# The last stage of a hybrid mLSTM, convolution and cross-attention layer: another order of its jobs, and the squares of the output added on GpSimd

## The chip, the cores and the metric

The kernel runs on the 8 cores of one Trainium2 chip as one program. Each core takes 256 tokens of the prompt and one of 8 sample sequences of 8 tokens, so 264 tokens; the cores don't talk to each other. The metric is device time in microseconds of the slowest core. The median of 3 runs of the kernel before is 788.94 us (785.73 to 789.11).

## The reference

One decoder layer: a norm, one input projection, three head groups (a matrix memory, a gated short convolution, attention into 256 memory tokens), one output projection of width 2048, a residual and a last norm. The change is about the memory attention, the output projection and the last norm:

```python
qx = q_x.reshape(B, T, XA_HEADS, XA_HEAD_DIM)
s = jnp.einsum('bthd,bshd->bhts', qx, mem_k).astype(jnp.float32) * (XA_HEAD_DIM ** -0.5)
p = jax.nn.softmax(s, axis=-1).astype(x.dtype)
y_xa = jnp.einsum('bhts,bshd->bthd', p, mem_v).reshape(B, T, XA_WIDTH) * jax.nn.silu(z_x)

y = jnp.concatenate([y_ml, y_cv, y_xa], axis=-1) @ w_out
return (x + y, C, n, m, conv_new)
```

`memory_kv` makes the 4 heads of keys and values from the normed memory tokens, and `y_prompt` and `y_sample` are `rms_norm(x + y, g_final)`. The keys and values are outputs too.

## The kernel before

All is in fp32. A product on TensorE is made of three fp32r products (`split_product`): every operand is split into a high part, a rounded copy that ScalarE (ACT) makes, and a low part, the difference, made by VectorE (DVE) or GpSimd (POOL). Everything is feature-major: 128 features on the partitions, 264 tokens along the free axis.

A list of jobs, `JOBS`, made by `plan()`, is walked by the program of every engine, each doing its part of each job in the order of the list. So each engine's queue is fixed by the list, and a semaphore wait of an instruction holds all that stands behind it on its engine. The jobs of the last stage are:

- `ft(mk, h)` and `ft(mv, i)`: memory keys of head h (24 products), memory values of two heads (48 products). `ft(qx, h)`: the queries.
- `xa_scores h`, `xa_probs h`, `xa_turn h`, `xa_out h`: scores and exponentials, the division by their sum, the transposes of the probabilities (tiles `pth`, `ptl`, `pts`), and the p-v product into a row of `y`. Below they are scores, probabilities, turn and p-v, with heads 0 to 3.
- `y_split n`: splits a part of the 16 rows of `y` into `yh` and `yl`; `Y_PARTS` says which.
- `out f half`: half of the product of `w_out` for output tile f (8 of the 16 rows of `y`, 24 products, given by `OUT_ROWS`), into PSUM bank f % 4. After the second half DVE adds the residual (`rs`), ACT squares it (`sqo`, two buffers) and scales it (`xres`).
- `final`: the sum of the squares over all features, its inverse root, the scaling and the store.

Weights come in units of 512 KB through three buffers `raw`; ACT writes the high half of a unit into one of three slots of `sth`, and DVE or POOL the low half into `stl`. `PREP[j]` says at which job a unit is split, before the job's own work; unit s is split at the job that uses unit s - 2 and needs the slot of unit s - 3 to be free. `ON_POOL` says which engine makes the low half.

PSUM has four banks for the outputs of the last stage (0 to 3) and four as a ring: group g of a job takes bank 4 + g % 4 and waits (`begin`) until group g - 4 has been read (`freed`). The groups are numbered in the order of the jobs.

## Time and profile before

| what | value |
|---|---|
| median of 3 runs | 788.94 us |
| profiled execution | 790.5 us |
| its span (core 7, the slowest) | 788.9 us |
| spans of the 8 cores | 775.2 to 788.9 us |
| TensorE matmuls busy | 747.1 us, 95% of the span |
| VectorE, ScalarE, GpSimd busy | 400.8, 316.6, 194.5 us |
| fp32 products of ones with `sqo` in line | 7, and one final |

The page is of core 7. The busy time of TensorE is what bounds the kernel over the whole span; the rows further down are of the last 100 us, on core 1, whose clock isn't lowered there, and on core 7. In a row of the timeline the first column is the start from the span's start, the second how long it took in us, and a bracket at the end is the idle time of the engine just before and who ended it.

### The profile page before, as it was taken

The numbers are of one execution on the slowest core, as the hardware profiler recorded it, in microseconds if no ns is written. First come the engines' busy times: TensorE is split into PE (matmuls) and PEld (weight loads), VectorE is DVE, ScalarE is ACT, GpSimd is POOL, SyncE is SP. The second block draws the span as 40 slices with busy tenths as digits, with TensorE's granted clock in tenths as the row PEclk, the third lists the DMA queues.
The fourth block names the chain that finished last, engine by engine and source line by source line (L and its number), as shares of the span: only waits on it lengthen the run. The fifth ranks groups of instructions, "written<-read, shape, count | busy, mean of one in ns | idle before, by whom it ended". The sixth has DMA issues, their size and how long they took to land.

```text
span 788.9 us, 13205 instructions; the slowest of 8 cores (775.2 to 788.9 us)
## 1 busy us (share of the span) xinstructions
PE 747.1 (95%) x4711; PEld 669.1 (85%) x4711; DVE 400.8 (51%) x687; ACT 316.6 (40%) x607; POOL 194.5 (25%) x102
## 2 busy tenths in 40 slices
PE   6998999998989999999999999899999999988994
PEld 5876788998988888898888889689888899878993
DVE  4555371667755544544556263654463337652423
ACT  4443452465524323434523423452234155374441
POOL 2323231200021212115332111622120035424240
PEclk8998999999989999999999999899999999999898
DMA  8312330446511312136231116622220423444441
GB/s 241 124 58 90 108 108 1 161 118 206 169 71 54 113 50 79 28 107 254 86 103 54 54 40 203 226 81 107 81 81 27 155 71 115 132 159 134 134 134 56
DMA packets 25896, 86.23 MB, mean 109 GB/s; under 512 B 3304, under 2 KB 4328, under 8 KB 25704
## 3 DMA queue, kind: packets, MB, share of 16 engines
q1 hardware_dynamic: 25384, 85.35, 33.9%
q8 instruction: 39, 0.64, 0.3%
q14 instruction: 25, 0.20, 0.1%
q10 hardware_dynamic: 448, 0.04, 0.0%
HBM read 81.12 MB, written 4.25 MB: 108 GB/s over the span
## 4 chain that ended last, share of the span: by engine, by line
PE 80%; DVE 8%; DMA 4%; issue 4%; ACT 4%; POOL 1%; DVEq 1%; ACTq 0%; POOLq 0%; SPq 0%
PE bank L586 25%; PE bank L588 23%; PE bank L587 23%; DMA raw<-w_all 3%; DVE kvl L1161 1%; ACT sth L909 1%; DMA xraw<-x_pre 1%; PE bank L580 1%; PE bank L581 1%; DVE stl L1161 1%; PE bank L572 1%; PE bank L748 1%; PE bank L773 1%; DVE yc L1343 1%; PE bank L617 0%
## 5 line engine op out<-in xcount | busy, mean ns | idle before, releaser
L512 POOL TENSOR_TENSOR xraw<-xraw,cols 128x1024 f32<-128x1024 f32 x56 | 117.8, 2105 | 376.3 <-DMA xraw<-x_pre 306.2
L586 PE MATMUL bank<-kvh,xth 128*128 128x512 f32 (+1 forms) x456 | 182.0, 399 | 7.9 <-DVE kvl L1161 7.9
L588 PE MATMUL bank<-kvh,xtl 128*128 128x512 f32 (+1 forms) x456 | 179.2, 393 | 0.0
L587 PE MATMUL bank<-kvl,xth 128*128 128x512 f32 (+1 forms) x456 | 179.1, 393 | 0.0
L586 PE MATMUL bank<-xnh,sth 128*128 128x264 f32 (+1 forms) x384 | 112.4, 293 | 1.4 <-DVE stl L1161 1.4
L588 PE MATMUL bank<-xnh,stl 128*128 128x264 f32 (+1 forms) x384 | 110.7, 288 | 0.0
L587 PE MATMUL bank<-xnl,sth 128*128 128x264 f32 (+1 forms) x384 | 110.3, 287 | 0.0
L586 PEld LDWEIGHTS bank<-kvh,xth 128*128 128x128 f32 x456 | 88.1, 193 | 25.7 <-issue 9.4
L588 PEld LDWEIGHTS bank<-kvh,xtl 128*128 128x128 f32 x456 | 87.9, 193 | 18.6
L1172 DVE TENSOR_TENSOR xtl<-xraw,xth 128x1024 fp32r<-128x1024 f32 x56 | 76.5, 1366 | 51.5 <-ACT xth L923 49.9
L587 PEld LDWEIGHTS bank<-kvl,xth 128*128 128x128 f32 x456 | 88.1, 193 | 16.3
L532 POOL TENSOR_TENSOR stl<-raw,sth 128x1024 fp32r<-128x1024 f32 x22 | 56.1, 2556 | 167.1 <-ACT sth L909 167.1
L930 ACT ACTIVATE kh<-bank,wcol 128x256 fp32r<-128x256 f32 x42 | 20.0, 475 | 178.3 <-PE bank L588 178.3
L1161 DVE TENSOR_TENSOR stl<-raw,sth 128x1024 fp32r<-128x1024 f32 x50 | 70.1, 1403 | 38.1 <-ACT sth L909 37.1
L909 ACT ACTIVATE sth<-raw 128x1024 fp32r<-128x1024 f32 x72 | 75.4, 1052 | 25.1 <-PE bank L588 21.2
L1195 DVE SCALAR_TENSOR_TENSOR kl<-bank,wcol,kh 128x256 fp32r<-128x256 f32 x42 | 20.3, 484 | 117.3 <-ACT vh L932 117.3
L586 PEld LDWEIGHTS bank<-xnh,sth 128*128 128x128 f32 x384 | 73.9, 192 | 2.5 <-issue 2.4
L587 PEld LDWEIGHTS bank<-xnl,sth 128*128 128x128 f32 x384 | 73.8, 192 | 0.1
L588 PEld LDWEIGHTS bank<-xnh,stl 128*128 128x128 f32 x384 | 73.5, 191 | 0.0
L923 ACT ACTIVATE xth<-xraw 128x1024 fp32r<-128x1024 f32 x56 | 59.2, 1056 | 11.0 <-POOL xraw L512 10.7
L586 PE MATMUL bank<-vh,kh 128*128 128x258 f32 x112 | 32.6, 291 | 7.3 <-DVE vl L1198 7.3
L586 PE MATMUL bank<-yh,sth 128*128 128x264 f32 x128 | 38.3, 300 | 1.0 <-DVE yl L1507 0.7
(370 smaller groups left out, 1364.8 us busy)
## 6 DMA issues: line engine op xcount, KB each, us to landing
raw<-w_all SPq DMA_DIRECT2D x87, 512.0 KB, 4.7
xraw<-x_pre SPq DMA_DIRECT2D x56, 512.0 KB, 3.9
xo<-x_own SPq DMA_DIRECT2D x2, 532.0 KB, 9.7
xres<-x_own SPq DMA_DIRECT2D x1, 1056.0 KB, 6.5
y_out<-rs SPq DMA_DIRECT2D x4, 264.0 KB, 2.7
c<-C_start SPq DMA_DIRECT2D x4, 258.0 KB, 5.3
C_own_out<-Cf SPq DMA_DIRECT2D x4, 258.0 KB, 2.8
C_smp_out<-c SPq DMA_DIRECT2D x4, 258.0 KB, 3.0
```

The costliest lines, as they stand in the source:

```text
L512: pool.tensor_tensor(r, r, gmain.unsqueeze(2).broadcast_to([P, KD, P]), ALU.mult).then_inc(S["x_scaled"], 1)
L532: pool.tensor_tensor(lo, raw_of(n), hi.bitcast(F32), ALU.subtract).then_inc(low_done(n)[0], 1)
L572: pe.matmul(bank[2][:, at + 16:at + 18], ssq[:, i % 4, :], ones[:, 0:2], start=True, stop=True, skip_group_check=True).then_inc(S["x_gated ...
L586: pe.matmul(out, lhs[0], rhs[0], start=first, stop=False, skip_group_check=True)
L587: pe.matmul(out, lhs[0], rhs[1], start=False, stop=False, skip_group_check=True)
L588: return pe.matmul(out, lhs[1], rhs[0], start=False, stop=last, skip_group_check=True)
L909: act.activation(halves(n)[0], raw_of(n), ACT.Copy).then_inc(S["w_high"], 1)
L923: act.activation(xth[:, p % 2], xraw[:, p % XRAW], ACT.Copy).then_inc(S["x_high"], 1)
L930: act.activation(kh[:, s, :], of[:, 0:HD], ACT.Identity, scale=wcol[:, i, h:h + 1]).then_inc(S["kv_high"], 1)
L1161: dve.tensor_tensor(lo, raw_of(n), hi.bitcast(F32), ALU.subtract).then_inc(low_done(n)[0], 1)
L1172: dve.tensor_tensor(xtl[:, p % 2], xraw[:, p % XRAW], xth[:, p % 2].bitcast(F32), ALU.subtract).then_inc(S["x_low"], 1)
L1195: dve.scalar_tensor_tensor(kl[:, s, :], of[:, 0:HD], wcol[:, i, h:h + 1], kh[:, s, :].bitcast(F32), ALU.mult, ALU.subtract).then_inc(S["kv ...
```

## The change

The jobs of the last stage are put in another order. mk 3 stands before scores 2. out(2,0) stands before scores 3 and mv 0, not behind them. Turn 2 stands before p-v 0, and p-v 1 comes before mv 1, so that two p-v products stand between the two halves of the values. out(3,0) stands before p-v 2 and 3. The second halves of output tiles 0 to 2 are cut in two: `begun` does the first four rows of `y` of each, and `out f 1` the last four. `Y_PARTS` has six parts instead of five: the rows of heads 0, 1 and of heads 2, 3 are split apart. Three weight units are split at jobs given by name. The low part of the values is made before the copy for the output, and the p-v product waits for the low part alone.

The squares: before, each `sqo` was multiplied with ones on TensorE and summed in PSUM. Now POOL adds the squares of tiles 0 to 6 in `sqa`, and TensorE multiplies `sqa` with ones once, after the last output product, and then the last square in `final`.

```diff
-             ("root", h), ft("qx", 3), ("xa_turn", 0), ("xa_probs", 1), ("xa_scores", 2), ("rows", h), ft("mk", 3), ("xa_turn", 1),
-             ("xa_probs", 2), ("xa_scores", 3), ft("mv", 0), ("xa_probs", 3), ("out", 2, 0), ("xa_out", 0), ("xa_turn", 2), ft("mv", 1),
-             ("xa_out", 1), ("xa_turn", 3), ("y_split", 2), ("xa_out", 2), ("y_split", 3), ("xa_out", 3), ("y_split", 4), ("out", 3, 0)]
+             ("root", h), ft("qx", 3), ("xa_turn", 0), ("xa_probs", 1), ft("mk", 3), ("xa_scores", 2), ("rows", h), ("xa_turn", 1),
+             ("xa_probs", 2), ("out", 2, 0), ("xa_scores", 3), ft("mv", 0), ("xa_probs", 3), ("xa_turn", 2), ("xa_out", 0), ("xa_out", 1),
+             ft("mv", 1), ("y_split", 2), ("xa_turn", 3), ("y_split", 3), ("out", 3, 0), ("y_split", 4), ("xa_out", 2), ("xa_out", 3), ("y_split", 5)]
+    jobs += [("begun", f) for f in range(3)]
...
+        at = {("mv", 1): jobs.index(ft("mk", 3)), ("mv", 3): jobs.index(("xa_out", 0)), ("w_out", 2, 1): jobs.index(("xa_out", 3))}.get(name, at)
...
+            if job[0] == "out" and job[2] == 1 and 1 <= job[1] < KD - 1:
+                f = job[1]
+                pool.wait_ge(S["out_squared"], f + 1)
+                wait(pool, S["squares_added"], f - 1)
+                pool.tensor_tensor(sqa[:, :], sqo[:, f % 2, :], sqo[:, 0, :] if f == 1 else sqa[:, :], ALU.add).then_inc(S["squares_added"], 1)
...
-                wait_freed(group_of("ft", "mv", h // 2))
+                pe.wait_ge(S["mv_low"], h // 2 + 1)
...
+                    if half == 1 and f < 3 and (k < KD // 2) != (kind == "begun"):
+                        continue
...
-                if f and half:
-                    out = begin(group_of("final")) if f == 1 else ring(group_of("final"))
-                    pe.wait_ge(S["out_squared"], f)
-                    pe.matmul(out[:, 0:N], ones[:, :], sqo[:, (f - 1) % 2, :], start=f == 1, stop=False).then_inc(S["out_summed"], 1)
+                if f == KD - 1 and half:
+                    pe.wait_ge(S["squares_added"], KD - 2)
+                    pe.matmul(begin(group_of("final"))[:, 0:N], ones[:, :], sqa[:, :], start=True, stop=False)
...
-                wait(act, S["out_summed"], f - 1)
+                if f >= 2:
+                    act.wait_ge(S["squares_added"], max(f - 2, 1))
...
+                    dve.tensor_tensor(mvl[:, :, c], halves_of, mvh[:, :, c].bitcast(F32), ALU.subtract).then_inc(S["mv_low"], 1)
                     dve.tensor_copy(mvs[:, :, c], halves_of).then_inc(S["mv_ready"], 1)
-                    dve.tensor_tensor(mvl[:, :, c], halves_of, mvh[:, :, c].bitcast(F32), ALU.subtract).then_inc(freed(gs[0]), 1)
+                    dve.wait_ge(S["mv_low"], i + 1)
+                    dve.wait_ge(S["mv_ready"], i + 1)
+                    dve.sem_inc(freed(gs[0]), 1)
```

The order on DVE from the reciprocal of head 1's sums (`rsum`) on; `stl` is the low half of a weight unit, here the second one of mv 0, `ktl` the low part of head 3's keys, `mx` the maxima of head 2's scores. Before:

```order
L1491 RECIPROCAL rsum<-sums 128x3 [waits ring3_freed,ring0_freed]
L1482 TENSOR_REDUCE mx<-bank 128x2 [waits ring3_freed,ring0_freed,ring0_filled]
L1484 TENSOR_REDUCE mx<-bank 8x1 [waits ring1_filled]
L1485 TENSOR_SCALAR mx<-mx 128x3 [waits dve_step]
L1447 TENSOR_TENSOR hb<-hb,rd 128x528
L1450 SCALAR_TENSOR_TENSOR y<-hb,gheads,sz 128x264 [waits dve_step]
L1450 SCALAR_TENSOR_TENSOR y<-hb,gheads,sz 128x264
L1161 TENSOR_TENSOR stl<-raw,sth 128x1024 [waits w_high]
L1382 TENSOR_TENSOR ktl<-bank,kth 128x256 [waits mk_high,mk_ready]
```

The same stretch of DVE now:

```order
L1510 RECIPROCAL rsum<-sums 128x3 [waits ring3_freed,ring0_freed]
L1177 TENSOR_TENSOR stl<-raw,sth 128x1024 [waits w_high]
L1398 TENSOR_TENSOR ktl<-bank,kth 128x256 [waits mk_high,mk_ready]
L1501 TENSOR_REDUCE mx<-bank 128x2 [waits ring3_freed,ring0_freed,ring1_filled]
L1503 TENSOR_REDUCE mx<-bank 8x1 [waits ring2_filled]
L1504 TENSOR_SCALAR mx<-mx 128x3 [waits dve_step]
L1466 TENSOR_TENSOR hb<-hb,rd 128x528
L1469 SCALAR_TENSOR_TENSOR y<-hb,gheads,sz 128x264 [waits dve_step]
```

The weight split and `ktl` moved ahead of head 2's maxima and of the rows `hb` and `y`.

The order on ACT from the last part of `y` on (`yh`): `sth` is the high half of a weight unit, `sqo` the square of an output tile and `xres` its scaling. Before:

```order
L1123 ACTIVATE yh_110<-y 128x1056 [waits ring3_filled,ring0_freed]
L909 ACTIVATE sth<-raw 128x1024 [waits raw_loaded2,ring3_filled]
L909 ACTIVATE sth<-raw 128x1024 [waits raw_loaded0,out_projected]
L1128 ACTIVATE sqo<-rs 128x264 [waits res_ready]
L1130 ACTIVATE xres<-rs,cols 128x264
L909 ACTIVATE sth<-raw 128x1024 [waits raw_loaded1,out_projected]
L1128 ACTIVATE sqo<-rs 128x264 [waits res_ready]
L1130 ACTIVATE xres<-rs,cols 128x264
L909 ACTIVATE sth<-raw 128x1024 [waits raw_loaded2,out_projected]
L1128 ACTIVATE sqo<-rs 128x264 [waits res_ready,out_summed]
```

Now:

```order
L1138 ACTIVATE yh_110<-y 128x528 [waits ring0_filled,ring3_freed,ring0_freed]
L923 ACTIVATE sth<-raw 128x1024 [waits raw_loaded1,out_projected]
L923 ACTIVATE sth<-raw 128x1024 [waits raw_loaded2,out_projected]
L1144 ACTIVATE sqo<-rs 128x264 [waits res_ready]
L1146 ACTIVATE xres<-rs,cols 128x264
L1144 ACTIVATE sqo<-rs 128x264 [waits res_ready]
L1146 ACTIVATE xres<-rs,cols 128x264
L1144 ACTIVATE sqo<-rs 128x264 [waits res_ready,squares_added]
L1146 ACTIVATE xres<-rs,cols 128x264
L923 ACTIVATE sth<-raw 128x1024 [waits raw_loaded0,out_projected]
```

Two high halves stand ahead of the first square now, and no other between the first three squares; the third square waits for POOL's first add.

The end of POOL's queue: `memT` is the memory's scaling, the `stl` behind it are low halves of weight units, `rs` the last two tiles of the result. Before:

```order
L537 TENSOR_TENSOR memT<-memT,cols 128x2048
L553 COPY nbs<-c_152 128x256
L532 TENSOR_TENSOR stl<-raw,sth 128x1024 x18
L544 TENSOR_TENSOR rs<-xres,tz 128x528
L1523 UNCONDITIONAL_BRANCH
```

Now:

```order
L564 COPY nbs<-c_152 128x256
L537 TENSOR_TENSOR stl<-raw,sth 128x1024 x15
L551 TENSOR_TENSOR sqa<-sqo 128x264
L551 TENSOR_TENSOR sqa<-sqo,sqa 128x264 x2
L537 TENSOR_TENSOR stl<-raw,sth 128x1024
L551 TENSOR_TENSOR sqa<-sqo,sqa 128x264
L537 TENSOR_TENSOR stl<-raw,sth 128x1024
L551 TENSOR_TENSOR sqa<-sqo,sqa 128x264
L537 TENSOR_TENSOR stl<-raw,sth 128x1024
L551 TENSOR_TENSOR sqa<-sqo,sqa 128x264
L555 TENSOR_TENSOR rs<-xres,tz 128x528
```

The 18 low halves are still there. The first add stands behind the 15th of them, that of w_out(4,0), and three adds stand ahead of the 16th, that of w_out(5,0).

## Rows read from the trace of the kernel before

**Rows 1.** Span and mean granted clock of TensorE, fastest and slowest core.
```profile
core 1: 775.2 us, clock 0.986
core 7: 788.9 us, clock 0.969
```
**Rows 2.** TensorE's waits, core 1, 680 to 780: total us, times, longest.
```profile
PE bank L586 <- DVE ktl L1382: 1.7, 1, 1.7
PE bank L586 <- DVE mvl L1388: 1.7, 1, 1.7
PE bank L586 <- DVE stl L1161: 1.6, 1, 1.6
```
**Rows 3.** Timeline of TensorE: two rows of core 1, three of core 7; window of core 7.
```profile
690.14 0.59 PE L824 MATMUL bank<-kts,qxs 128*8 128x256 f32 x2 [0.66 <-DVE qxl L1374]
...
762.87 0.61 PE L866 MATMUL bank<-sqo,ones 128*128 128x264 f32 x2
...
698.52 0.59 PE L824 MATMUL bank<-kts,qxs 128*8 128x256 f32 x2 [0.68 <-DVE qxl L1374]
...
701.04 0.41 PE L588 MATMUL bank<-memh,stl 128*128 128x256 f32 x1
...
776.47 0.61 PE L866 MATMUL bank<-sqo,ones 128*128 128x264 f32 x2
...
695.00:736.90 41.90, 35.67 (x236) 33.15 (x235) 16.80 (x38) 21.16 (x47) 11.90 (x5) 0.84 0.41 127
```
**Rows 4.** Timeline of TensorE, core 1: ones with `sqo` between output products.
```profile
744.15 0.61 PE L866 MATMUL bank<-sqo,ones 128*128 128x264 f32 x2
...
750.27 0.28 PE L588 MATMUL bank<-yh,stl 128*128 128x264 f32 x1
750.39 0.61 PE L866 MATMUL bank<-sqo,ones 128*128 128x264 f32 x2
...
750.96 0.28 PE L587 MATMUL bank<-yl,sth 128*128 128x264 f32 x1
```
**Rows 5.** Timeline of ACT, core 1: head 1's probabilities.
```profile
690.92 0.91 ACT L1101 ACTIVATE pf<-pf,rsum 128x256 f32<-128x256 f32 x2 [1.05 <-DVE rsum L1491]
691.73 0.49 ACT L1102 ACTIVATE ps<-ps,rsum 8x256 f32<-8x256 f32 x1
```
**Rows 6.** Timelines of DVE and POOL, core 1, 672 to 678.
```profile
672.89 2.76 DVE L1438 SCALAR_TENSOR_TENSOR hb<-tho,num 128x528 f32<-128x528 f32 x1 [0.20 <-DVE c L1458]
675.75 0.71 DVE L1439 TENSOR_TENSOR hb<-hb,num 128x528 f32<-128x528 f32 x1
...
672.69 2.40 POOL L532 TENSOR_TENSOR stl<-raw,sth 128x1024 fp32r<-128x1024 f32 x1 [5.63 <-ACT sth L909]
```
**Rows 7.** Timelines of ACT, DVE and TensorE, core 1: between mv 0 and mv 1.
```profile
704.88 0.58 ACT L1038 ACTIVATE mvh<-bank 128x512 fp32r<-128x512 f32 x1
...
709.19 0.57 ACT L1111 ACTIVATE pth<-bank 128x512 fp32r<-128x512 f32 x1
...
706.17 0.68 DVE L1388 TENSOR_TENSOR mvl<-bank,mvh 128x512 fp32r<-128x512 f32 x1
...
709.39 1.22 DVE L1161 TENSOR_TENSOR stl<-raw,sth 128x1024 fp32r<-128x1024 f32 x1 [2.45 <-ACT sth L909]
...
710.76 0.36 PE L586 MATMUL bank<-sth,memh 128*128 128x256 f32 x1 [1.57 <-DVE stl L1161]
```
**Rows 8.** Timelines of ACT, DVE and POOL, core 1: output stage.
```profile
739.02 0.42 ACT L1128 ACTIVATE sqo<-rs 128x264 f32<-128x264 f32 x1 [1.82 <-DVE rs L1513]
739.35 0.50 ACT L1130 ACTIVATE xres<-rs,cols 128x264 f32<-128x264 f32 x1
739.76 1.04 ACT L909 ACTIVATE sth<-raw 128x1024 fp32r<-128x1024 f32 x1
...
738.44 0.43 DVE L1513 TENSOR_TENSOR rs<-bank,xres 128x264 f32<-128x264 f32 x1
...
768.08 1.81 POOL L544 TENSOR_TENSOR rs<-xres,tz 128x528 f32<-128x528 f32 x1 [12.51 <-DVEq L1517]
```

More of the change, by code:

```diff
@@ L52 @@
 OUT_ROWS = ((0, 1, 2, 3, 4, 5, 8, 9), (10, 11, 6, 7, 12, 13, 14, 15))
-Y_PARTS = ((0, 0, 0, 6), (0, 6, 8, 10), (1, 0, 10, 12), (1, 2, 6, 8), (1, 4, 12, 16))
+Y_PARTS = ((0, 0, 0, 6), (0, 6, 8, 10), (1, 0, 10, 12), (1, 2, 6, 8), (1, 4, 12, 14), (1, 6, 14, 16))
 RING = 4
@@ L128, in plan @@
             stream.append((j, job[1:]))
-        elif job[0] == "out":
+        elif job[0] == "begun":
+            stream.append((j, ("w_out", job[1], 1)))
+        elif job[0] == "out" and not (job[2] and job[1] < 3):
             stream.append((j, ("w_out",) + job[1:]))
@@ L358, in build_program @@
     pth, ptl = place("pth", [P, 2, 2, OWN], F32R), place("ptl", [P, 2, 2, OWN], F32R)
+    sqa = place("sqa", [P, N])
     xres, rs, sqo, msf = place("xres", [P, KD, N]), place("rs", [P, KD, N]), place("sqo", [P, 2, N]), place("msf", [P, N])
@@ L849, in _ @@
                 m.then_inc(filled(gs[0])[0], 1)
-            elif kind == "out":
-                f, half = job[1:]
+            elif kind == "begun" or kind == "out":
+                f, half = (job[1], 1) if kind == "begun" else job[1:]
                 out = bank[f % 4]
@@ L861, in _ @@
                                       half == 0 and k == 0, half == 1 and k == KD - 1)
+                if kind == "begun":
+                    continue
                 m.then_inc(S["out_projected"], 1)
-                if f and half:
-                    out = begin(group_of("final")) if f == 1 else ring(group_of("final"))
-                    pe.wait_ge(S["out_squared"], f)
-                    pe.matmul(out[:, 0:N], ones[:, :], sqo[:, (f - 1) % 2, :], start=f == 1, stop=False).then_inc(S["out_summed"], 1)
+                if f == KD - 1 and half:
+                    pe.wait_ge(S["squares_added"], KD - 2)
+                    pe.matmul(begin(group_of("final"))[:, 0:N], ones[:, :], sqa[:, :], start=True, stop=False)
             elif kind == "final":
@@ L1119, in _ @@
                     act.wait_ge(*stepped("rows", H - 1))
-                if job[1] == 4:
-                    g = group_of("xa_out", H - 1)
-                    act.wait_ge(freed(g), g // RING + 1)
+                if job[1] >= 4:
+                    for h in (2 * job[1] - 8, 2 * job[1] - 7):
+                        g = group_of("xa_out", h)
+                        act.wait_ge(freed(g), g // RING + 1)
                 act.activation(yh[half][:, k:k + b - a, :], y[:, a:b, :], ACT.Copy).then_inc(S["y_high"], 1)
```

## The prediction

> **What bounds the kernel now.** I read the cores first [rows 1]: they do the same work, and the time is that of core 7, 13.7 us behind core 1. The page gives TensorE 747.1 us busy in a span of 788.9, so it is the bound, and only what removes TensorE work or TensorE waiting counts. The change touches nothing before the job mk 3, so the stretch is the last 100 us. TensorE's waits there [rows 2] are short and few: 1.7 us for `ktl` (before the scores of head 3), 1.6 for a weight split (before mv 1), 1.7 for `mvl` (before the third p-v product); together 5.0. I lay the new order on core 1's rows, because core 7's are mixed with a second effect. From the second product of scores 2 to the first in-line product of the last squares core 1 takes 762.87 - 690.14 = 72.7 us and core 7 776.47 - 698.52 = 77.9 [rows 3]: the same instructions and 5.2 us more. Core 7's matmuls take 0.41 us in mk 3, against 0.28 at full clock [rows 3, 4]; its granted clock over 41.9 us is 0.84, thus partly at 1.2 GHz instead of 2.4.
>
> **Part 1, squares on POOL: -2.6 us.** The product of ones with `sqo` is two matmul records. Start to start, the step from it past the next weight's first matmul is 750.96 - 750.39 = 0.57 us, and an ordinary step is 0.12 [rows 4]: it costs 0.45. Seven stand in line before, one stays (with `sqa`, at the same place, before the final one): 6 x 0.45 = 2.7, less 0.1 for rounding. One unit of 24 products takes (6.24 - 0.45) / 2 = 2.9 us, from 744.15 to 750.39 for two [rows 4]; half a unit 1.45. The final chain (sum, scale, store) is unchanged. POOL's add of 264 columns is not in the trace: the nearest are POOL's 2.40 for 1024 elements a partition [rows 6] and 1.81 for 528, and DVE's 0.43 for 264 [rows 8]. I take 2.40 x 264 / 1024 = 0.6, with ends 0.43 and 1.81.
>
> **Part 2, up to mv 1: +2.5 us.** mk 3 now stands before scores 2 and starts at 688.5. Its bank is wanted again by the second half of turn 1, four groups later, so turn 1 waits until `ktl` has left it. Ahead of `ktl` on DVE now stands the split of the second of mv 0's two weight units. ACT makes its high half after the probabilities of head 1 (from 690.92, 1.3 us) [rows 5] and the high half of the first unit (1.04 [rows 8]): it is done at 694.15. DVE issues at 694.25. But POOL splits the first unit from 693.3 to 695.7 (2.40 [rows 6]), and a DVE instruction with both inputs in SBUF doesn't advance beside POOL's: `hb` took 2.76 us from 672.89, POOL being at work until 675.09, and a like one 0.71 alone [rows 6]. So the split (1.2 alone [rows 7]) ends at 696.8, `ktl` at 697.2, and turn 1 goes on at 697.4 after 4.0 us of idling. Before, scores 3 started at 696.47 with the same work done. The Trainium skill (SBUF — State Buffer, "SBUF: two separate sides") says that such a pair of instructions holds the shared port in turn and that the second fully blocks; the trace agrees. Without it the split would end at 695.5 and this part cost 1.3 us less.
>
> Then out(2,0) takes 2.9 (to 700.5), scores 3 1.3, mv 0 5.8: it ends at 707.7. Behind it comes a chain that before ran beside out(2,0), which is now used up: `mvh` 0.58, `mvl` 0.68, the copy `mvs` the same, the reciprocal, two probabilities 0.91 and one 0.49, `pth` 0.57, a high half 1.04, a low half 1.23, with some 0.1 between each [rows 7, 5, 8]: 714.4. TensorE has turn 2 (0.9), a wait of 1.0 for `mvl`, and two p-v products (1.1 each) to fill 6.7 us, and idles 2.5 more. mv 1 starts at 714.4 against 710.76 [rows 7], 3.6 late, with one p-v product (1.1) more behind it: +2.5.
>
> **Part 3, from mv 1's end (call it E) to the output: -0.7 us.** Before, one p-v product and turn 3 were followed by the wait of 1.7 [rows 2]. Now turn 3 and out(3,0) cover it. What comes late instead is the freeing of turn 3's banks: DVE's `yl` waits for POOL's split of w_out(0,1) (until E+3.85), then `ptl` and `pts` end at E+5.1, and p-v 3 waits 0.4. begun 0 to 2 follow from E+6.45 without a wait if the split of w_out(1,1) on DVE (E+5.75) begins before POOL's of w_out(2,1) (E+6.0). If POOL is first, begun 1 is 1.7 late; that is one end of this term. The last rows of `y` come at E+12.05, as `yl` for heads 0 and 1 waits behind POOL until E+9.25: another 0.6. So -1.7 + 0.4 + 0.6 = -0.7, ends -1.7 and +1.0.
>
> **Part 4, the split pipeline in the output stage: +2.6 us.** Let T be the end of out(0,1). Now ACT makes the high halves of w_out(3,1) (T+1.15) and w_out(4,0) (T+2.6) before any square; POOL's low half of w_out(4,0) ends at T+5.15. DVE's first residual waits behind the split of w_out(3,1), so squares 0 and 1 are done at T+4.2. The third square needs the first add, and that stands on POOL behind the split: T+5.85. From there by ACT's and DVE's durations [rows 8]: square 2 and scale T+6.8, high half of w_out(4,1) T+7.8, its low half T+9.1, wanted at T+8.7 (wait 0.5); residual 3 T+9.5; square 3 and scale T+10.4; high half of w_out(5,0) T+11.4; POOL's low half T+13.9, wanted at T+12.15: wait 1.9. After that each split is just in time (0.2 in all). Before, the same chain ran 2.4 us earlier and nothing waited. With the add at 0.43 this is 2.3; at 1.81 two adds make it 5.0; if the third square weren't held, 0.5.
>
> **Sum.** On a core at full clock -2.6 + 2.5 - 0.7 + 2.6 = +1.8 us. Transfers: the moved weight units are issued when the unit three before them is split, some 5 us ahead of their use, `xres` 6 us later with 40 us to spare; neither is on the path. For the slowest core I add 0.8: half of 1.7, which is a third of core 7's 5.2 [rows 3], as its clock was low after three of its waits (the small ones ahead of mk 3, that before mv 1, that before p-v 2), since idles of 4.0 and 2.5 us are longer than any before. The profiled execution took 790.5 (span 788.9 and 1.6 around it): 790.5 + 1.8 + 0.8 = 793.1. It lay 1.6 above the median of the runs shown, 788.94; I forecast the median: 791.5 us.
>
> **Rivals.**
> Faster: the two gaps really close. That is what out(3,0) before p-v 2 and out(2,0) before scores 3 are placed for, and rows 2 show 1.6 and 1.7 us there. If ACT's chain before mv 1 were ready within turn 2 and the two p-v products, the gain is 2.6 + 1.6 + 1.7 = 5.9: 783.0. Against it: the chain is 6.7 us long by its rows, the work beside it 4.2. It decides below 4.2. Chance 0.13.
> No new wait in the output stage: if ACT does a square before the high halves find their slots free, part 4 falls away: 791.5 - 2.6 = 788.9. For it: the wait at out(5,0) is 1.9 us at the end of a chain of a dozen steps, and 0.2 a step undoes it. Against: ACT's order is fixed, and two high halves stand ahead of the squares. Chance 0.22.
> Clock: each core, the slowest too, gets two more stretches at 1.2 GHz, behind the idle of 4.0 and that of 2.5: 791.5 + 2 x 1.7 = 794.9. For it: core 7's stretches each came behind an idle of TensorE. Against: core 1 had idles of 1.75, 1.57 and 1.74 and lost nothing. The Trainium skill (TensorE: Matmul & The Clock Gate, "What's actually happening") has the slow clock as the default that activity lifts, which speaks for this case; the trace bears it out on core 7 only. Chance 0.25.
> POOL's add is slow (1.81), or POOL gets to the split of w_out(2,1) first: +1.7 to +2.4, 793.5. Chance 0.05.
> My forecast: 0.35, own range 789.5 to 793.5.
>
> **How the numbers follow.** About 0.5%, 3.9 us, is what can be told from no change, so faster is under 785.0 and slower over 792.9. Faster: nearly all of the first rival, 0.12. Slower: 0.10 of my forecast's upper part, 0.19 of the clock case, 0.04 of the last: 0.33. The rest, 0.55, is the same. The range takes in 0.07 of the faster case and nearly all others: 785.0 to 796.0.
>
> **What would show it.** In the changed profile: an idle of TensorE of about 4 us before turn 1's second half, released by `ktl`; about 2.5 before mv 1, released by `stl`; none before p-v 2; a wait of about 2 us for POOL's `stl` at out(5,0); one product of ones in line instead of seven; POOL's add 0.6 us; more stretches of low granted clock behind the long idles, on most cores. If the wait before turn 1 is under 2 us or that before mv 1 under 1, part 2's working is wrong and the kernel is faster than I say; if out(5,0) doesn't wait, part 4 is.

## The result, and the profile after

The changed kernel takes 791.64 us (median of 20 runs), the kernel before 788.29 us (20 runs on the same chips): a ratio of 1.0044 with a 95% interval of 1.0024 to 1.0064. The forecast was 791.5 us with a range of 785 to 796 and 0.55 on "no change to be told"; the ratio lies just inside 0.5%. So the time came out, but not by the sum alone. The change was forecast at +2.6 us and measured at +3.35; the 788.94 us that it was added to, the median of three runs, lies 0.65 above the 788.29 of the twenty. One term of the sum was mis-sized, and the clock did more than I had given it. The rest of this text takes them apart. The ratios and what is compared below leave out runs in which one die of the chip was slowed down as a whole.

The profiled execution took 793.1 us, its span is 791.6. The spread between the cores, in the same view as [rows 1]:

```profile
core 3: 782.2 us, clock 0.980
core 7: 791.6 us, clock 0.971
```

The fastest core is now 782.2 us, where it was 775.2, and the slowest 791.6, where it was 788.9: the fast cores lost 7 us and the slow one 2.7. A change that only lengthened the chain by a fixed amount would have moved both alike. The twenty runs say the same more weakly: the mean of the 8 cores' spans is 785.5 us and that of the slowest core 789.8, where the runs of the kernel before beside the experiments, on three chips, have 780.3 to 780.8 and 785.7 to 786.2. So the cores lose 5 us in the mean, and the slowest about 4.

TensorE's waits, core 7, 680 to 790 (us in total, times, longest), against [rows 2]:

```profile
PE bank L847 <- DVE ktl L1398: 3.8, 1, 3.8
PE bank L597 <- DVE stl L1177: 3.2, 2, 2.7
PE bank L597 <- POOL stl L537: 1.8, 1, 1.8
PE bank L597 <- DVE mvl L1403: 1.2, 1, 1.2
PE bank L883 <- ACT sqo L1144: 0.8, 1, 0.8
```

Where three waits of 1.6 to 1.7 us stood, there are now one of 3.8 (before turn 1's second half), one of 2.7 (before mv 1), one of 1.2 (before p-v 0) and one of 1.8 (before out(5,0)). The places where TensorE started again, and two matmuls on the way, from its timeline on core 7:

```profile
705.79 0.35 PE L847 MATMUL bank<-ident,ps 8*128 8x8 f32 x2 [3.83 <-DVE ktl L1398]
706.89 0.42 PE L597 MATMUL bank<-yh,sth 128*128 128x264 f32 x1
...
711.10 0.29 PE L599 MATMUL bank<-yh,stl 128*128 128x264 f32 x1
...
725.47 0.55 PE L597 MATMUL bank<-sth,memh 128*128 128x256 f32 x1 [2.69 <-DVE stl L1177]
...
745.91 0.36 PE L597 MATMUL bank<-yh,sth 128*128 128x264 f32 x1 [0.33 <-DVE yl L1526]
...
756.09 0.36 PE L597 MATMUL bank<-yh,sth 128*128 128x264 f32 x1 [0.51 <-DVE stl L1177]
...
760.99 0.36 PE L597 MATMUL bank<-yh,sth 128*128 128x264 f32 x1 [1.75 <-POOL stl L537]
```

The row at 706.89 is a matmul of out(2,0), just behind the longest wait: 0.42 us, where the same form takes 0.29 at 711.10. The windows of core 7 say why (us, busy time and count of PE, PEld, DVE, ACT, POOL, then the granted clock, DMA share, GB/s):

```profile
697.30:704.10 6.80, 4.65 (x36) 3.84 (x35) 2.66 (x6) 4.86 (x10) 4.64 (x2) 0.99 0.91 298
704.10:710.90 6.80, 5.11 (x24) 5.12 (x25) 5.00 (x11) 2.86 (x10) 0.12 (x1) 0.51 0.51 168
717.70:724.50 6.80, 3.88 (x33) 3.56 (x32) 2.64 (x6) 3.83 (x7) 0.90 (x1) 1.00 0.25 77
724.50:731.30 6.80, 5.83 (x27) 5.86 (x28) 1.50 (x3) 0.44 (x1) 2.47 (x1) 0.50 0.56 155
```

The clock is at its lower level, 1.2 GHz, from 704.1 to 710.9 and from 724.5 to 731.3. On core 7 each stretch begins late in a long wait and goes on into the work behind it. All 8 cores have two such stretches there, each 3.4 or 6.8 us long; some begin only up to 1.1 us behind the wait's end, and on core 5 the second one begins ahead of the wait before mv 1, behind that before p-v 0. Cores 3 and 5 have a third, earlier one, behind a wait of 0.73 us some 26 us into the tail that is defined next.

To compare kernels without what happened earlier on a core, I measure from here on the **tail** of each core: from the end of the last product of the prompt's prefix (out<-in `bank<-kvh,xth`) to the end of the last product with `sqo`, both from TensorE's timeline. "Clean" is the tail of a core whose clock wasn't lowered in it.

| tail, us | cores 0 to 7 | mean | clean |
|---|---|---|---|
| before | 144.2, 141.9, 141.9, 144.9, 141.9, 144.0, 144.3, 147.1 | 143.8 | 141.9 |
| after | 148.2, 148.5, 149.2, 149.0, 149.3, 149.3, 149.5, 149.1 | 149.0 | 144.35, from an experiment below |

So at full clock the change costs 2.4 us, and low clock a further 4.7 in the mean (3.9 to 5.2), where before it cost 1.9 in the mean and 5.2 on the slowest. The slowest core, 7, goes from 147.1 to 149.1, as its span does within a microsecond; the median over runs moves by 3.35, between this and the mean's 5.2, since it isn't the same core with the same stretches that ends last in every run.

### The profile page after: what moved, and what is told of

It is laid out like the page before. It is cut to its first block, busy times and chain, and to the rows that moved or that the text cites. A ratio compares the mean times of both kernels' runs of the same rounds, so it can differ in the third digit from the quotient of the medians.

```text
span 791.6 us, 13208 instructions; the slowest of 8 cores (782.2 to 791.6 us)
## 1 busy us (share of the span) xinstructions
PE 744.6 (94%) x4699; PEld 666.2 (84%) x4699; DVE 404.3 (51%) x688; ACT 316.3 (40%) x608; POOL 197.4 (25%) x108
## 4 chain that ended last, share of the span: by engine, by line
PE 78%; DVE 8%; ACT 4%; DMA 4%; issue 4%; POOL 1%; DVEq 1%; SPq 0%; ACTq 0%; POOLq 0%
PE bank L597 24%; PE bank L599 23%; PE bank L598 23%; DMA raw<-w_all 2%; ACT sth L923 2%; DMA xraw<-x_pre 2%; DVE stl L1177 1%; PE bank L591 1%; DVE yl L1526 1%; PE bank L592 1%; PE bank L583 1%; DVE kvl L1177 1%; PE bank L759 1%; PE bank L784 1%; DVE yc L1359 1%
## 5 line engine op out<-in xcount | busy, mean ns | idle before, releaser
L1188 DVE TENSOR_TENSOR xtl<-xraw,xth 128x1024 fp32r<-128x1024 f32 x56 | 73.7, 1317 | 55.5 <-ACT xth L937 53.9
L1177 DVE TENSOR_TENSOR stl<-raw,sth 128x1024 fp32r<-128x1024 f32 x50 | 78.7, 1575 | 41.6 <-ACT sth L923 40.5
```

The costliest lines, as they stand in the source:

```text
L1177: dve.tensor_tensor(lo, raw_of(n), hi.bitcast(F32), ALU.subtract).then_inc(low_done(n)[0], 1)
L1188: dve.tensor_tensor(xtl[:, p % 2], xraw[:, p % XRAW], xth[:, p % 2].bitcast(F32), ALU.subtract).then_inc(S["x_low"], 1)
```

## Experiments

Twelve kernels, each compared with the kernel before on the same chip (median of before 787.4, 787.5 and 788.0 us in the three groups of four).

| kernel | median, us | ratio to before, 95% | tail: mean, clean |
|---|---|---|---|
| squares_alone | 785.60 | 0.9975 (0.9952 to 0.9998) | 141.3, 139.85 |
| clock_fill | 786.43 | 0.9992 (0.9974 to 1.0011) | 144.5, 144.35 |
| three_sqo | 790.99 | 1.0034 (1.0013 to 1.0055) | 147.6, none |
| ktl_first | 787.71 | 1.0008 (0.9984 to 1.0033) | 145.5, 143.8 |
| mv0_dve | 787.21 | 1.0000 (0.9979 to 1.0021) | 146.3, 143.2 |
| squares_fill | 782.16 | 0.9938 (0.9913 to 0.9963) | 140.9, 139.9 |
| squares_timing | 783.40 | 0.9945 (0.9925 to 0.9965) | 141.0, none |
| squares_timing_fill | 780.68 | 0.9913 (0.9885 to 0.9942) | 138.7, 138.6 |
| fill_turn1 | 788.63 | 1.0021 (1.0001 to 1.0042) | 147.1, 144.4 |
| fill_mv1 | 789.32 | 1.0021 (1.0002 to 1.0040) | 146.4, none |
| order_alone | 796.28 | 1.0107 (1.0081 to 1.0133) | 151.1, none |
| mended_fill | 785.33 | 0.9976 (0.9957 to 0.9996) | 143.6, 142.6 |

**squares_alone: the old order, the squares on POOL.** The kernel before with the new adds on POOL and the single product with `sqa`:

```diff
+                pool.tensor_tensor(sqa[:, :], sqo[:, f % 2, :], sqo[:, 0, :] if f == 1 else sqa[:, :], ALU.add).then_inc(S["squares_added"], 1)
...
-                    pe.matmul(out[:, 0:N], ones[:, :], sqo[:, (f - 1) % 2, :], start=f == 1, stop=False).then_inc(S["out_summed"], 1)
+                if f == KD - 1 and half:
+                    pe.wait_ge(S["squares_added"], KD - 2)
+                    pe.matmul(begin(group_of("final"))[:, 0:N], ones[:, :], sqa[:, :], start=True, stop=False)
```

> The kernel before, in its own order, with only the squares moved: POOL adds them, TensorE multiplies the sum with ones once. My account (six in-line products of ones at 0.45 us removed, nothing new waited for, as each square is done before POOL's next weight split): -2.6 us, ratio 0.9967, TensorE's waits as before. Rival, the adds themselves hurt: POOL's add stands ahead of its next low half and holds DVE's split, so waits at the output tiles appear and the gain is under 1 us. Rival, the loss of the change lies in the squares and not in the order: slower than before by some 3 us.

The clean tail went from 141.9 to 139.85: -2.05 us, not -2.6. The three waits are unchanged. TensorE on core 7, from an early output product to the product with `sqa`, and beside it what DVE and POOL do once:

```profile
724.02 0.37 PE L593 MATMUL bank<-yh,sth 128*128 128x264 f32 x1
...
762.39 0.61 PE L872 MATMUL bank<-sqa,ones 128*128 128x264 f32 x2
...
738.43 1.23 DVE L1168 TENSOR_TENSOR stl<-raw,sth 128x1024 fp32r<-128x1024 f32 x1 [2.03 <-ACT sth L915]
739.58 0.43 DVE L1520 TENSOR_TENSOR rs<-bank,xres 128x264 f32<-128x264 f32 x1
...
738.52 1.75 POOL L547 TENSOR_TENSOR sqa<-sqo,sqa 128x264 f32<-128x264 f32 x1
740.78 0.76 POOL L547 TENSOR_TENSOR sqa<-sqo,sqa 128x264 f32<-128x264 f32 x1 [0.51 <-ACT sqo L1135]
```

From 724.02 to 762.39 there are 312 products in 38.37 us, 0.123 each, so two units of 24 take 5.90. Before, two units and one product of ones took 6.24 [rows 4]: the product of ones costs 0.34, not 0.45. In my reading of [rows 4] I took the step from its start past the next matmul's (0.57) and took one ordinary step (0.12) off. But two steps next to an fp32 product don't show what it costs over a whole unit; the period over many products does, and 6 x 0.34 = 2.05 is what the clean tail lost. An add on POOL takes 0.76 us, and 1.75 when DVE's split (until 739.66) has begun just before it.

**clock_fill: the changed kernel with its long waits filled.** 14 matmuls of ones with ones in the wait before turn 1's second half, 3 before p-v 0 and 10 before mv 1. They go to a bank that is free there, and nobody reads them. They replace idling, so they are not meant to change when the awaited work is done.

```diff
+        def keep_busy(n):
+            for _ in range(n):
+                pe.matmul(bank[3][:, :], ones_r[:, :], ones_r[:, :].unsqueeze(1).broadcast_to([P, 4, P]), start=True, stop=True)
...
+                if h == 1:
+                    keep_busy(14)
...
+                if name == ("mv", 1):
+                    keep_busy(10)
```

> The changed kernel with 14 matmuls of 512 columns (0.22 us each, results thrown away, into bank 3, which nothing uses then) in the 3.8 us wait before turn 1's second half, 10 in the 2.7 us wait before mv 1 and 3 in the 1.2 us wait before p-v 0. They fill the waits without lengthening them. If the low granted clock behind the two long waits is what the changed kernel pays beyond its 1.8 us of order: no stretch of low clock on any core between 690 us and the end of the output products, each core's last stage 149.0 -> 145.6 us (from the last prefix product to the last sum), ratio to the kernel before 0.999 to 1.000. Rival, the clock falls by itself, whatever TensorE does: stretches and ratio as in the changed kernel, 1.004.

All 8 cores kept the higher clock through the whole tail, and 7 of them have tails of 144.3 to 144.4 (the eighth 145.8, with another wait in it). Core 2: the 14 fills and the row of turn 1's second half behind them, then the windows that answer to the two at low clock in after:

```profile
695.54 3.45 PE L574 MATMUL bank<-ones_r 128*128 128x512 f32 x14
699.68 0.26 PE L855 MATMUL bank<-ident,ps 8*128 8x8 f32 x2 [0.69 <-DVE ktl L1408]
```

```profile
697.40:704.20 6.80, 6.11 (x42) 4.95 (x40) 5.93 (x12) 2.27 (x8) 0.71 (x1) 1.00 0.54 172
717.70:724.50 6.80, 6.80 (x59) 6.61 (x58) 0.00 (x0) 1.37 (x2) 1.69 (x2) 1.00 0.45 154
```

The waited-for work comes when it came before (turn 1's second half starts 74.2 us into the tail, in after 74.15); what goes is only what followed. Out(2,0) takes 3.2 us instead of 5.3 (core 7 of after) and mv 1 5.9 instead of 8.5: 2.1 + 2.6 = 4.7, the whole difference of the tails. The low clock is shown as the cause, and idling as what brings it.

**fill_turn1 and fill_mv1: one wait filled, the other left.** The same 14, or the same 10, alone.

> The changed kernel with 14 throw-away matmuls (ones times ones, 512 columns, into bank 3, read by nobody) in the wait of 3.8 us before turn 1's second half, and none elsewhere. Theory (each of the two long waits brings its own stretch of low clock): the stretch behind turn 1 goes on all cores, the one behind the wait of 2.7 us before mv 1 stays on nearly all; of the 4.7 us that the two cost a core, 2.2 go and 2.5 stay, so the tail is 146.8 us on most cores and the ratio to before 1.002. Rival (the first stretch brings the second: an engine that has just been slow falls again sooner): without the first the 2.7 wait is passed at full clock on most cores, tail 144.4, ratio 0.999.

> The changed kernel with 10 throw-away matmuls in the wait of 2.7 us before mv 1 only; the wait of 3.8 us before turn 1's second half is left. Theory: the stretch of low clock behind turn 1 stays on all cores (6.8 or 3.4 us long), that behind mv 1 goes: tail 146.5 us, ratio to before 1.0015. Rival (the stretches belong to this part of the program by what the chip is doing there, whatever TensorE waits for): low clock at mv 1 stays, tail near 149, ratio 1.004.

With turn 1 filled, the stretch there is gone on all cores, and the one behind the wait before mv 1 stays on 7 of 8. On core 1 it doesn't come, and its tail is the clean one, 144.4, although its wait of 2.7 is there unfilled: so the fills themselves change nothing in the time. The windows of that core, over the wait and behind it:

```profile
717.00:724.00 7.00, 4.32 (x36) 4.26 (x37) 3.05 (x7) 3.69 (x6) 2.31 (x1) 1.00 0.27 85
724.00:731.00 7.00, 7.00 (x60) 6.81 (x59) 1.26 (x2) 2.91 (x5) 1.88 (x2) 1.00 0.40 130
```

With mv 1 filled, the first stretch stays on all 8 (3.4 or 6.8 us long), the second is gone on all; tails 145.8 to 147.9. So each wait has its own stretch. Over the clean tail it costs 1.5 us where it is 3.4 us long and up to 3.0 where it is 6.8, once other stretches and waits of the same core are taken off. Both rivals fall: the second stretch doesn't need the first, and neither belongs to its place in the program. Both ratios are 1.0021.

**ktl_first: `ktl` ahead of the weight split on DVE.** The second unit of mv 0 is split one job later.

```diff
-        at = {("mv", 1): jobs.index(ft("mk", 3)), ...
+        at = {("mv", 1): jobs.index(("xa_scores", 2)), ...
```

> The changed kernel with the second weight unit of mv 0 split one job later (at scores 2 instead of mk 3), so that ktl stands ahead of that split on DVE. My account: the wait before turn 1's second half falls from 3.8 to about 1.0 us, since ktl no longer waits for POOL; but head 2's maxima now stand behind the split, so scores 3 wait about 1.7 us for their bank: 1.1 us less in all, and mv 0 starts 1.1 earlier. Rival, the 3.8 us come from something other than the bank of mk 3 being read late: that wait stays over 3 us.

Core 2:

```profile
PE bank L597 <- ACT pf L1105: 1.8, 1, 1.8
...
PE bank L847 <- DVE ktl L1398: 0.9, 1, 0.9
```

The wait before turn 1 fell from 3.8 to 0.9 and a new one of 1.8 came before scores 3: of 2.9 us the clean tail kept 0.55 (144.35 to 143.8). What stood ahead of `ktl` stands ahead of the next thing now. But these two waits brought low clock on one core of 8 only, where the one of 3.8 brought it on all; the mean tail fell by 3.5 us, and most of the 0.0036 of ratio comes from there.

**mv0_dve: no split on POOL beside DVE's.** The first unit of mv 0 is split by DVE too.

```diff
-            elif item[1] in (("mv", 1), ("mv", 3)):
+            elif item[1] in (("mv", 0), ("mv", 1), ("mv", 3)):
```

> The changed kernel with the low half of mv 0's first weight unit made on DVE instead of POOL, so that nothing runs on POOL while DVE makes the second. Lock theory (a DVE instruction with two inputs in SBUF stands still beside POOL's): both splits follow each other on DVE at 1.2 us each, ktl is done 1.0 us earlier in spite of DVE's longer queue, and the wait before turn 1's second half falls from 3.83 to 2.8 us; each split shows 1.22 us instead of 2.5 for the second. Rival, DVE's long split has another cause (its input comes late): with more work ahead of it on DVE the wait grows to 4 us or more.

First in after, core 7, then here, core 7 (two timelines, the latter of DVE alone):

```profile
701.88 2.35 POOL L537 TENSOR_TENSOR stl<-raw,sth 128x1024 fp32r<-128x1024 f32 x1 [1.64 <-ACT sth L923]
...
702.78 2.52 DVE L1177 TENSOR_TENSOR stl<-raw,sth 128x1024 fp32r<-128x1024 f32 x1 [3.40 <-ACT sth L923]
705.23 0.41 DVE L1398 TENSOR_TENSOR ktl<-bank,kth 128x256 fp32r<-128x256 f32 x1
```

```profile
696.23 2.36 DVE L1177 TENSOR_TENSOR stl<-raw,sth 128x1024 fp32r<-128x1024 f32 x2 [2.45 <-ACT sth L923]
698.51 0.42 DVE L1398 TENSOR_TENSOR ktl<-bank,kth 128x256 fp32r<-128x256 f32 x1
```

Two splits on DVE take 2.36 us; one beside POOL's took 2.52, and it ended 1.07 after POOL's (704.23). The wait before turn 1 fell from 3.8 to 2.7. DVE standing still beside POOL is shown, with its 1.1 us on the path. The clean tail is 143.2, shorter than ktl_first's 143.8, and the ratio 1.0000. The wait that is left, 2.7 us, was still followed by low clock on 7 of 8 cores.

**three_sqo: three buffers for the squares.** The third square no longer needs POOL's first add.

```diff
-place("sqo", [P, 2, N])
+place("sqo", [P, 3, N])
...
-                    act.wait_ge(S["squares_added"], max(f - 2, 1))
+                    act.wait_ge(S["squares_added"], max(f - 3, 1))
```

> The changed kernel with three buffers for the squares instead of two, so that the third square waits for no add. My chain for the output stage: the wait at out(4,1) goes from 0.5 to 0, that at out(5,0) from 1.75 to 0.5 or less, 1.7 us less in all. Rival, those waits come from ACT's order (two high halves ahead of the first square) and DVE's (the first residual behind the split of w_out(3,1)) alone: out(5,0) still waits over 1.2 us. All else as in the changed kernel.

The wait before out(4,1) went, that before out(5,0) fell from 1.75 to 1.3 only; 1.0 us together, not 1.7. The timelines of DVE and POOL, core 4, show a step that I had left out:

```profile
742.24 1.61 DVE L1177 TENSOR_TENSOR stl<-raw,sth 128x1024 fp32r<-128x1024 f32 x1 [2.74 <-ACT sth L923]
...
742.00 0.76 POOL L551 TENSOR_TENSOR sqa<-sqo,sqa 128x264 f32<-128x264 f32 x1
```

POOL's second add is now early enough to lie beside DVE's split, which takes 1.61 us instead of 1.23. What POOL's low half of w_out(5,0) waits for is then ACT, not an add; ACT and POOL of the same core:

```profile
745.08 1.99 ACT L923 ACTIVATE sth<-raw 128x1024 fp32r<-128x1024 f32 x2
...
746.26 2.37 POOL L537 TENSOR_TENSOR stl<-raw,sth 128x1024 fp32r<-128x1024 f32 x1 [0.54 <-ACT sth L923]
```

ACT's high half stands in its queue behind square 3, whose residual stands on DVE behind the split of w_out(4,1). So the rest of the wait is the order on ACT and DVE, which the buffers don't touch: the rival, over 1.2 us at out(5,0), was right there. Which place in that order costs it isn't shown, as no run moves a high half.

**order_alone: the new order, the squares summed in line as before.**

```diff
+                if f and half:
+                    out = begin(group_of("final")) if f == 1 else ring(group_of("final"))
+                    pe.wait_ge(S["out_squared"], f)
+                    pe.matmul(out[:, 0:N], ones[:, :], sqo[:, (f - 1) % 2, :], start=f == 1, stop=False).then_inc(S["squares_added"], 1)
```

> The changed kernel's order with the squares summed in line on TensorE as before (7 products of ones with sqo between output products, no add on POOL); so the new order alone. Additive reckoning: the squares on POOL were worth 2.05 us in the old order, so the tail would be 149.0 + 2.05 = 151.1 and the ratio 1.0044 + 0.0025 = 1.007. By the rows of the changed kernel's core 7 I expect something less: out(1,1) ends at 748.5 and square 0 is done at 750.2, so TensorE waits 1.7 us there before the first product of ones; but the third square no longer waits for POOL's first add, and the waits of 0.5 before out(4,1) and 1.75 before out(5,0) are eaten by these 1.7. Tail 149.0 + 1.7 + 2.05 - 2.25 = 150.5 us, clock stretches as in the changed kernel, ratio 1.0065 (1.004 to 1.009). Rival (the waits of 0.5 and 1.75 come from the two high halves ahead of the squares and stay whatever sums them): tail 152.5 or more.

Core 1, where TensorE stands behind out(1,1):

```profile
743.14 0.68 PE L875 MATMUL bank<-sqo,ones 128*128 128x264 f32 x2 [2.04 <-ACT sqo L1138]
743.47 0.48 PE L591 MATMUL bank<-yh,sth 128*128 128x264 f32 x1
```

A wait of 2.0 (1.7 expected) for square 0, none before out(4,1) or out(5,0), tails of 150.5 on five cores and 151.1 in the mean. So the new order wants the squares off TensorE: square 0, which has two high halves ahead of it on ACT, comes too late for an in-line sum. The ratio, 1.0107, is above the 1.0065 that I expected and above my 1.009; the tails explain 7.3 us in the mean of the 8.2 that the medians lie apart. The remainder I can't place.

**mended_fill: the new order with all that helped it.** ktl_first, three_sqo and fills of 3, 3 and 10 in one kernel.

> The changed kernel with what helped it apart put together: ktl ahead of the weight split on DVE (the wait before turn 1 was 0.97 then, with 1.77 before scores 3), three buffers for the squares (wait 1.0 us less in the output stage) and throw-away matmuls in the waits before turn 1 (3), mv 1 (10) and p-v 0 (3). Clean tail: 143.9 with ktl first, less 1.0 for the buffers, so 142.9 us on every core, no low clock, ratio to before 0.9975. The same mending made the old order 138.6 and 0.991; so the new order should stay some 4 us behind the old one in either form. Rival (the new order is as good as the old once its waits are mended, the gaps it closed being worth 3 us): tail under 140.5 and ratio under 0.995.

Clean tail 142.6, ratio 0.9976; on three cores one stretch of 3.4 us at low clock, behind the wait before scores 3, which has no fill. Two long waits are left on core 2: that before scores 3, which ktl_first had brought and which ends with ACT's `pf`, and that of three_sqo before out(5,0):

```profile
PE bank L601 <- ACT pf L1115: 1.8, 1, 1.8
PE bank L601 <- POOL stl L537: 1.3, 1, 1.3
```

**squares_fill, squares_timing, squares_timing_fill: the old order mended.** The old order with the squares on POOL and, in turn: fills of 2, 6, 5 and 6 matmuls in its waits (before scores 2's second part, scores 3, mv 1, p-v 2); the timing parts of the change (the low part of the values ahead of the copy and p-v waiting for it alone, the splits of the second weight units of mv 0 and mv 1, named `("mv", 1)` and `("mv", 3)`, at other jobs); both, with fills of 2, 3, 1 and 4.

```diff
+        at = {("mv", 1): jobs.index(("xa_turn", 1)), ("mv", 3): jobs.index(("xa_probs", 3))}.get(name, at)
...
-                wait_freed(group_of("ft", "mv", h // 2))
+                pe.wait_ge(S["mv_low"], h // 2 + 1)
```

> The kernel before with the squares on POOL, and matmuls whose results are thrown away in four of its waits (2 before the second product of scores 2, 6 before scores 3, 5 before mv 1, 6 before p-v 2; 0.22 us each). Clock theory: the low clock behind these waits goes, every core's last stage takes 139.9 us (squares alone: 139.8 to 144.6), ratio to the kernel before 0.994. Rival, on the slowest core low clock in the prefix decides and not that in the last stage: ratio as for the squares alone, 0.9975.

> The kernel before with the squares on POOL and with its own order of the products, but three waits shortened on the engines that cause them: the second weight unit of mv 0 is split behind ktl, the second of mv 1 ahead of the probabilities of head 3, and the low part of the values is made before their copy. By the same chains as in the prediction: the wait before scores 3 1.75 -> 0.9 us, that before mv 1 1.57 -> 0, that before p-v 2 1.74 -> 1.1, the last stage at full clock 139.85 -> 136.9, fewer stretches of low clock, ratio 0.993. Rival, the waits move on to turn 3 or mv 0 and the last stage stays over 139 us.

> The kernel before with the squares on POOL, the three shortened waits and throw-away matmuls in what is left of them (2, 3, 1 and 4 of 0.22 us). If what is left of the waits still lets the clock fall, this takes it away: every core's last stage at 136.9 to 137.3 us, ratio 0.991. If the shortened waits no longer bring low clock, the fill brings nothing and lengthens the stage by up to 0.3 us: ratio as without it.

With the fills there is no stretch of low clock behind a filled wait, and the ratio is 0.9938 where squares_alone had 0.9975; but the intervals of the two overlap, and the mean tail fell by 0.4 us only (141.3 to 140.9), as only 4 of the 8 cores of squares_alone had low clock in their tails. The timing alone did less than I expected. Core 6, its waits and the starts of mv 0 and mv 1:

```profile
PE bank L594 <- DVEq L1399: 1.9, 1, 1.9
PE bank L594 <- DVE ptl L1506: 1.0, 1, 1.0
PE bank L594 <- DVE ktl L1390: 0.9, 1, 0.9
...
699.67 0.37 PE L594 MATMUL bank<-sth,memh 128*128 128x256 f32 x1 [0.99 <-DVE ptl L1506]
...
712.04 0.36 PE L594 MATMUL bank<-sth,memh 128*128 128x256 f32 x1
```

Before scores 3 the wait was halved (1.75 to 0.9) and before mv 1 it is gone, both as expected. But a new one of 1.0 stands before mv 0, for a bank that `ptl` frees, which is what the rival named, and before p-v 2 it grew from 1.7 to 1.9 where I expected 1.1. (The row on DVEq is an increment in DVE's queue, the one that frees the bank of the values.) The three waits went from 5.1 to 3.8 us in all, and seven of the cores had low clock behind the one before p-v 2. With the fills the clean tail is 138.6 (136.9 to 137.3 expected), 1.3 us under that of squares_fill, and seven of eight cores show no low clock in it:

```profile
core 3: 778.4 us, clock 0.982
...
core 7: 769.5 us, clock 0.988
```

780.68 us, 0.9913 of before (0.9885 to 0.9942): the lowest of all, faster than both kernels, though from 6 runs and with an interval that overlaps those of squares_fill and squares_timing.

## Why the prediction was right where it was, and wrong where it wasn't

How far each milestone lies into the tail, at full clock: before, core 1, and clock_fill, core 2 (us; for out(0,1) of before 24 products of 0.123 are added to the start of out(3,0), 99.4).

| | before | now | difference |
|---|---|---|---|
| mv 1 starts | 87.7 | 91.64 | +3.9 |
| out(0,1) starts | 102.3 | 103.83 | +1.5 |
| end | 141.9 | 144.33 | +2.4 |

From these rows and the waits, term by term:

| term | predicted | measured |
|---|---|---|
| squares on POOL | -2.6 | -2.05 |
| up to mv 1, less one p-v product of 1.15 | +2.5 | +2.8 |
| from mv 1's end to the output | -0.7 | -0.9 |
| output stage | +2.6 | +2.3 by its waits, +2.6 by difference |
| sum at full clock | +1.8 | +2.4 |
| low clock, slowest core | +0.8 | about -0.5 in the profiled execution, +1 by the medians (3.35 - 2.4) |

**The squares** are the mis-sized term: 6 x 0.34 = 2.05 (0.34 from the period), where I had 6 x 0.45 from two neighbouring starts. I had the whole period, 6.24 for two units, in the same sentence and divided it with the wrong 0.45, so nothing in the sum contradicted it. The add on POOL was estimated at 0.6 and takes 0.76. By 2.40 for 1024 elements and 0.76 for 264 it is 0.19 us and 2.16 ns an element: I had scaled without the fixed part.

**Part 2** is right in its mechanism and its sizes: waits of 4.0, 1.0 and 2.5 us were forecast, 3.83, 1.19 and 2.69 came. The 4.0 rested on DVE not advancing beside POOL; mv0_dve took POOL's split away and 1.1 us went. The Trainium skill (SBUF — State Buffer, "SBUF: two separate sides") has it that of a DVE instruction with two SBUF inputs and a GpSimd one that reads SBUF, whichever starts first has the shared port pair for the whole instruction and the other fully blocks. By that rule, the trace agrees: POOL's started first, and DVE's split ended 1.07 us after it.

**Part 3** was right: p-v 3 waits 0.33 (0.4 forecast), the last rows of `y` cost 0.33 (0.6), begun 1 doesn't wait, and the wait of 1.7 before the third p-v product is gone. The order does close its gaps; it pays for them further up.

**Part 4** came as said for out(4,1) (0.5, and 0.5 forecast) and out(5,0) (1.75, 1.9 forecast), and nothing behind them waits (0.2 forecast). But I put nearly all of it down to the two buffers ("if the third square weren't held, 0.5"): with three buffers 1.3 us stayed. That sentence was wrong: the larger part is the order on ACT and DVE, which three_sqo left as it was. My reason for it, the two high halves ahead of the first square, isn't shown: the kernel before has two there as well, and what is new in the order lists is that three squares with their scalings stand between the second and the third.

**The clock.** The step that failed is "for the slowest core I add 0.8", with no loss for the others. The clock case, which I gave 0.25, is what happened: on all 8 cores a stretch at 1.2 GHz came with both long waits, 4.7 us a core in the mean. I held against it that core 1 had idled 1.75, 1.57 and 1.74 us and lost nothing. That row said nothing of waits twice as long, and it was one core: in the same execution cores 2 and 4 lost nothing either, but 0, 3, 5 and 6 had stretches of low clock too, not core 7 alone. In the kernels with these waits, the one of 3.8 was followed by low clock on 32 of 32 cores (after, three_sqo, fill_mv1, order_alone), the one of 2.7 before mv 1 had it on 41 of 48 (after, fill_turn1, ktl_first, mv0_dve, three_sqo, order_alone; on 4 of the 41 the stretch began ahead of that wait, behind the 1.2 us before p-v 0), the one of 2.7 before turn 1 on 7 of 8 (mv0_dve), and the filled ones on none of 32 (clock_fill, fill_turn1, fill_mv1). The case priced the slowest core at +3.4, though: 794.9. The median came to 791.64. In the profiled execution the slowest core of before had already lost 5.2 us in its tail, so that it had little left to lose; that the other runs are like it is inferred from their spans and not traced. What the term needed is a price per core, with the price of before taken off: 4.7 - 5.2 = -0.5 for the slowest core and 4.7 - 1.9 = +2.8 in the mean.

So 791.5 against 791.64 is partly luck: -2.6 was too good by 0.55, part 2 by 0.3, and the clock term, at +0.8, took the place of something between -0.5 and +2.8, with +1 by the medians. The change comes out 0.75 short (2.6 against 3.35), and the three runs that I started from lie 0.65 too high.

The other rivals: the gaps that really close (783.0) fell with the waits that appeared; no new wait in the output stage (788.9) fell with the 0.5 and 1.75; an add as slow as 1.81 came once on each core in squares_alone (1.75) and nowhere in core 7's tail of after.

**Is the order worth anything?** In the best version of each that I ran, the new order reaches 0.9976 (mended_fill) and the old one 0.9913 (squares_timing_fill), and the intervals don't meet; in clean tails 142.6 and 138.6. The new order isn't mended to its end there: mv0_dve's edit isn't in it, and the wait before scores 3 has no fill. What the faster kernels gained comes from the squares on POOL (2.05 us), from the clock, and from small moves of splits (1.3 us); the new order costs 4 us against the mended old one, as far as both are mended here. The gaps of 1.6 and 1.7 us that it was to close (the second did, the first came back as 2.7) were traded for the longer chain from mv 0 to mv 1, which had out(2,0) beside it before, and for the wait for `ktl`, which grew from 1.7 to 3.8.

## What to carry to other kernels

When TensorE is the bound, price a new wait twice: its own length, and what the work behind it loses if the clock falls; and take off what the waits of before already lose, core by core, since the metric is the slowest core. Read the cost of one instruction in a stream from the period over many, not from the distance of two starts. When a wait is removed, follow the queue of the engine that ended it: with `ktl` ahead of the split, 2.4 of the 2.9 us taken from one wait came back at later places.

## What the runs showed of the hardware that I had not expected

- Low clock came with a wait of 3.8 us on all cores and with one of 2.7 on most; in these places it lasts 3.4 or 6.8 us and takes 1.5 to 3.0 us from the work beside and behind it. Throw-away matmuls in the same waits, with the same work awaited, kept all 8 cores at 2.4 GHz through the tail and were worth 0.5% (1.0044 to 0.9992). The Trainium skill (TensorE: Matmul & The Clock Gate, "What's actually happening") has the slow clock as the default, which activity lifts; the filled waits bear it out.
- The same wait doesn't do the same on every core: of 2.7 us before mv 1, 7 of 48 passed at full clock, and one of 0.73 us had a stretch of low clock behind it on 2 of 8 cores of after.
- POOL's add of 264 columns took 0.76 us alone and 1.75 beside a split that DVE had begun just before, and DVE's split took 1.61 instead of 1.23 beside an add that POOL had begun before it: small operations on POOL hold up DVE and are held up by it.
- An fp32 product of 264 columns among fp32r products costs 0.34 us, as much as 2.8 of them (0.123 each).
